# Splitting the last whole k tile of the experts' first product into two rounded parts

**Trace summary.** One profiled execution on the slowest core, in us unless ns is written; L12 is line 12 of the kernel. 1 busy time (PEld: TensorE's weight loads), 2 busy tenths in 40 slices (PEclk: granted clock), 3 DMA queues, 4 the chain that ended last, 5 costly groups with the idle time before them and its releaser, 6 DMA issues.

```text
span 2700.6 us, 29219 instructions
## 1 busy us (share of the span) xinstructions
PE 2514.6 (93%) x10970; PEld 1861.8 (69%) x10970; DVE 1829.0 (68%) x2580; ACT 1378.7 (51%) x1896; POOL 108.5 (4%) x52
## 2 busy tenths in 40 slices
PE   5998788988969999999999999999989999998889
PEld 3443344566856777777777777777769978776667
DVE  5347863566547888888888888888873366526663
ACT  3432223343335667676666677666655442325672
POOL 0000000000002000000000000000240000000000
PEclk8989888998988999999999999999989999999999
DMA  7310020154446999999999999999982332331210
GB/s 247 94 63 1 0 63 16 32 187 153 161 131 253 368 375 368 375 370 372 367 376 369 375 367 375 367 373 374 413 333 80 108 110 80 92 101 63 78 63 32
DMA packets 197124, 575.44 MB, mean 213 GB/s; under 512 B 14792, under 2 KB 114248, under 8 KB 161712
## 3 DMA queue, kind: packets, MB, share of 16 engines
q1 hardware_dynamic: 176720, 516.55, 52.9%
q10 hardware_dynamic: 13344, 31.77, 3.1%
q0 software_dynamic: 6912, 25.17, 2.4%
HBM read 552.99 MB, written 20.47 MB: 212 GB/s over the span
## 4 chain that ended last, share of the span: by engine, by line
PE 83%; DVE 9%; ACT 3%; DMA 2%; issue 2%; ACTq 0%; DVEq 0%
PE bank L139 19%; PE bank L1879 12%; PE bank L1884 12%; PE bank L1881 12%; PE bank L472 7%; PE bank L1906 4%; PE bank L147 3%; PE bank L2947 2%; PE bank L1398 2%; PE bank L1399 2%; PE bank L1400 2%; PE bank L1892 1%; PE bank L432 1%; PE bank L1159 1%; DVE work L999 1%
## 5 line engine op out<-in xcount | busy, mean ns | idle before, releaser
L1997 DVE TENSOR_TENSOR rounded_ring<-ring,rounded 128x1024 fp32r<-128x1024 f32 x448 | 524.1, 1218 | 12.3 <-ACT rounded L1991 8.1
L1879 PE MATMUL bank<-rounded 128*128 128x512 f32 x1408 | 458.3, 407 | 2.9 <-ACT rounded L1991 2.9
L1991 ACT ACTIVATE rounded<-ring 128x1024 fp32r<-128x1024 f32 x448 | 438.9, 1061 | 3.0 <-DMA ring<-in_w_dn 2.4
L1881 PE MATMUL bank<-rounded 128*128 128x512 f32 x1408 | 435.8, 391 | 0.0
L1879 PEld LDWEIGHTS bank<-rounded 128*128 128x128 f32 x1408 | 258.3, 189 | 76.5 <-issue 19.6
L1881 PEld LDWEIGHTS bank<-rounded 128*128 128x128 f32 x1408 | 265.2, 188 | 57.3
L1997 DVE TENSOR_TENSOR rounded_end<-work,rounded 128x1024 fp32r<-128x1024 f32 x256 | 296.0, 1217 | 2.6 <-ACT rounded L1991 2.6
L1884 PE MATMUL bank<-rounded_ring,rounded 128*128 128x512 f32 x896 | 278.1, 392 | 5.3 <-DVE rounded_ring L1997 5.3
L1991 ACT ACTIVATE rounded<-work 128x1024 fp32r<-128x1024 f32 x256 | 250.0, 1057 | 5.1 <-DMA work<-in_w_dn 5.1
L139 PE MATMUL bank<-h_hi,w_hi 128*128 128x512 f32 x512 | 209.6, 409 | 15.2 <-DVE h_lo L2679 9.8
L2644 DVE TENSOR_TENSOR w_lo<-ring,w_hi 128x1024 fp32r<-128x1024 f32 x100 | 117.9, 1220 | 144.5 <-ACT w_hi L2635 144.4
(11 more groups left out here) (411 smaller groups left out, 3980.6 us busy)
## 6 DMA issues: line engine op xcount, KB each, us to landing
ring<-in_w_gu SPq DMA_DIRECT2D x192, 1024.0 KB, 7.1
work<-in_w_gu SPq DMA_DIRECT2D x64, 1024.0 KB, 6.5
work<-in_w_dn SPq DMA_DIRECT2D x64, 1024.0 KB, 6.8
ring<-in_w_dn SPq DMA_DIRECT2D x64, 1024.0 KB, 7.3
ring<-in_a_w_in SPq DMA_DIRECT2D x24, 1024.0 KB, 5.2
ring<-in_w_in SPq DMA_DIRECT2D x20, 1024.0 KB, 5.4
work<-in_w_ada SPq DMA_DIRECT2D x18, 1024.0 KB, 5.0
expert_rows<-work ACTq DMA_DIRECT2D x31, 512.0 KB, 8.0
```

The costliest lines, as they stand in the source:

```text
L1879: pe.matmul(bank[:, :], lo, w_hi[:, n * 512:(n + 1) * 512], start=first, stop=False)
L1881: pe.matmul(bank[:, :], hi, w_hi[:, n * 512:(n + 1) * 512], start=False, stop=False)
L1991: act.activation(e_w_hi[h % E_HALVES], w, ACT.Copy).then_inc(S["e_hi"], 1)
L1997: dve.tensor_tensor(w_lo, w, e_w_hi[h % E_HALVES].bitcast(F32), ALU.subtract).then_inc(S["e_lo"], 1)
```

**Timings so far.**

| before | |
|---|---|
| time, median of 3 runs | 2704.57 us (2701.99 to 2705.44) |
| the profiled execution: its own time, its span | 2702.58 us, 2700.6 us |
| TensorE (PE) matmuls, weight loads (PEld) | busy 93%, 69% of the span |
| VectorE (DVE), ScalarE (ACT), GpSimd (POOL) | busy 68%, 51%, 4% |
| granted TensorE clock, mean | 0.959 |
| chain of waits, by engine | PE 83%, DVE 9%, ACT 3%, DMA 2%, issue 2% |
| chain of waits, the lines of the experts' matmuls | L1879 12%, L1881 12%, L1884 12%, L1906 4%, L1892 1% |
| rounding one half on ScalarE (L1991) | 704 times, mean 1061 or 1057 ns |
| the rest of one half on VectorE (L1997) | 704 times, mean 1218 or 1217 ns |
| one expert, 1500.92 to 1537.68 and 1537.68 to 1574.46 us | 36.76 and 36.78 us; DVE busy 31.07, ACT 25.23 and 25.24 |

**Computes.**

```python
def run_block(args):                       # one expert, up to 128 tokens
    toks, e = args
    xb = h_pad[toks]                       # 128 x 1024
    gu = xb @ w_gu[e] + b_gu[e]            # first product, w_gu[e] is 1024 x 2048
    g, u = gu[:, :D_EXPERT], gu[:, D_EXPERT:]
    g = jnp.minimum(g, SWIGLU_LIMIT)
    u = jnp.clip(u, -SWIGLU_LIMIT, SWIGLU_LIMIT)
    act = (u + 1.0) * (g * jax.nn.sigmoid(SWIGLU_ALPHA * g))
    return act @ w_dn[e] + b_dn[e]         # second product, w_dn[e] is 1024 x 1024
```

**Patch.** The constant `PLAIN`, the number of k tiles of a first product that stay whole, goes from 1 to 0, and its code is taken out. A first product then has 16 halves instead of 14. ScalarE and VectorE do ten halves instead of eight ahead of the turned tokens of the next expert, and the index of the expert after it follows two halves later.

```diff
-        PLAIN = 1
-        UP_HALVES, DOWN_HALVES = 2 * (DK - PLAIN), 8
+        UP_HALVES, DOWN_HALVES = 2 * DK, 8
...
         def plan_up(e):
             for k in range(DK):
-                free = (S["up_w"], PLAIN * e + k + 1) if k < PLAIN else (S["w_used"], up_half(e, k, 1) + 1)
-                plan(f"up{e}", io["w_gu"][0][e][k * P:(k + 1) * P, :].unsqueeze(1), 1, 2048, free)
+                plan(f"up{e}", io["w_gu"][0][e][k * P:(k + 1) * P, :].unsqueeze(1), 1, 2048, (S["w_used"], up_half(e, k, 1) + 1))
...
             for k in range(lo, hi):
-                w, arrived = chunk(f"up{e}", k)
-                if k < PLAIN:
-                    pe.wait_ge(*arrived)
-                    for n in range(4):
-                        ins = pe.matmul(psum[n][:, :], xeT[e % 2][:, k, :], w[:, 0, n * 512:(n + 1) * 512],
-                                        start=k == 0, stop=False)
-                    ins.then_inc(S["up_w"], 1)
-                    continue
                 for half in range(2):
-                    pe_half(pe, up_half(e, k, half), psum[2 * half:2 * half + 2], xeT_hi[e % 2][:, k - PLAIN, :],
-                            xeT_lo[e % 2][:, k - PLAIN, :], lower_chunk(f"up{e}", k)[:, 0, HALF * half:HALF * half + HALF], False)
+                    pe_half(pe, up_half(e, k, half), psum[2 * half:2 * half + 2], xeT_hi[e % 2][:, k, :],
+                            xeT_lo[e % 2][:, k, :], lower_chunk(f"up{e}", k)[:, 0, HALF * half:HALF * half + HALF], k == 0)
...
 def act_turned_tokens(act, e):
-                n = PLAIN if q == 0 else 0
-                if n:
-                    act.activation(xeT[e % 2][:, 0:n, :].rearrange(FLAT), bank[:, 0:n * P], ACT.Copy, scale=1.0
-                                   ).then_inc(*astep.up())
-                act.activation(xeT_hi[e % 2][:, 4 * q + n - PLAIN:4 * q + 4 - PLAIN, :].rearrange(FLAT), bank[:, n * P:], ACT.Copy
-                               ).then_inc(S["xeT_hi"], 1)
+                act.activation(xeT_hi[e % 2][:, 4 * q:4 * q + 4, :].rearrange(FLAT), bank[:, :], ACT.Copy).then_inc(S["xeT_hi"], 1)
...
-                act_upper(act, up_parts(e, 0, 8))
+                act_upper(act, up_parts(e, 0, 10))
                 if e + 1 < E:
                     act_turned_tokens(act, e + 1)
-                act_upper(act, up_parts(e, 8, UP_HALVES))
+                act_upper(act, up_parts(e, 10, UP_HALVES))
...
-                dve_lower(dve, up_parts(e, 0, 8))
+                dve_lower(dve, up_parts(e, 0, 10))
...
-                dve_lower(dve, up_parts(e, 8, 10))
+                dve_lower(dve, up_parts(e, 10, 12))
                 if e + 2 < E:
                     dve_index(dve, e + 2)
-                dve_lower(dve, up_parts(e, 10, UP_HALVES))
+                dve_lower(dve, up_parts(e, 12, UP_HALVES))
```

More of the change, by code:

```diff
@@ L173 @@
 hf log_mm hd_turn hd_copy top_sub top_exp top place_mm rows slot sh_dup sh_turn sh_row c_row h_row gate_one
-pick pick_mm idx xe0 xe1 xe_turn xeT_hi xeT gate_turn gate_copy b_dn_in xb_mm xb b_w_in b_w_raw b_w_hi b_w sel e_hi e_lo w_used up_w up_done
+pick pick_mm idx xe0 xe1 xe_turn xeT_hi xeT gate_turn gate_copy b_dn_in xb_mm xb b_w_in b_w_raw b_w_hi b_w sel e_hi e_lo w_used up_done
 silu clip acted a_turn aT_hi aT ye ye_out0 ye_out1
@@ L309, in build @@
         n_early, n_dense = first_chunk["z"], len(chunks)
-        PLAIN = 1
-        UP_HALVES, DOWN_HALVES = 2 * (DK - PLAIN), 8
+        UP_HALVES, DOWN_HALVES = 2 * DK, 8
         N_HALVES = UP_HALVES + DOWN_HALVES
         def up_half(e, k, half):
-            return (N_HALVES * e - DOWN_HALVES if e else 0) + 2 * (k - PLAIN) + half
+            return (N_HALVES * e - DOWN_HALVES if e else 0) + 2 * k + half
         def down_half(e, j, half):
@@ L1604, in build @@
         index = [room.take(P, 1, dt=I32) for _ in range(2)]
-        xeT = [room.take(P, PLAIN, P) for _ in range(2)]
         ye = [room.take(P, D) for _ in range(2)]
@@ L1614, in build @@
         split_room = Room(rounded)
-        xeT_hi, xeT_lo = ([split_room.take(P, DK - PLAIN, P) for _ in range(2)] for _ in range(2))
+        xeT_hi, xeT_lo = ([split_room.take(P, DK, P) for _ in range(2)] for _ in range(2))
         b_w = split_room.take(2 * E, 2 * D)
@@ L1975, in up_parts @@
             for i in range(lo, hi):
-                k, half = PLAIN + i // 2, i % 2
+                k, half = i // 2, i % 2
                 w, arrived = chunk(f"up{e}", k)
@@ L2015, in dve_turned_tokens @@
             for q in range(2):
-                n = PLAIN if q == 0 else 0
-                here = slice(4 * q + n - PLAIN, 4 * q + 4 - PLAIN)
+                here = slice(4 * q, 4 * q + 4)
                 dve.wait_ge(S["xeT_hi"], 2 * e + q + 1)
-                dve.tensor_tensor(xeT_lo[e % 2][:, here, :].rearrange(FLAT), psum[TURN["xe", 2 * e + q]][:, n * P:],
+                dve.tensor_tensor(xeT_lo[e % 2][:, here, :].rearrange(FLAT), psum[TURN["xe", 2 * e + q]][:, :],
                                   xeT_hi[e % 2][:, here, :].rearrange(FLAT).bitcast(F32), ALU.subtract).then_inc(S["xeT"], 1)
```

**Forecast.** TensorE was taken to set the pace in the experts' stage, at 36.78 us an expert. The sum was 2704.6 + 81 (handover) + 49 (clock) = 2835 us, range 2803 to 2862 us, with chance 0.95 of slower.

**After the run.** Change in run time: +4.7%.

| | before | after |
|---|---|---|
| time, median of 4 runs | 2704.59 us (2701.99 to 2705.44) | 2831.78 us (2826.54 to 2833.87) |
| ratio to the kernel before | 1 | 1.0469, 95% interval 1.0451 to 1.0487 |
| span of the profiled execution | 2700.6 us | 2829.4 us |
| mean granted clock | 0.959 | 0.943 |
| one expert, by the copy-out of its banks | 36.76 to 36.82 us | 41.04 to 41.09, then 40.95 or 40.96 us |

What follows compares the result with a forecast made beforehand.

Steps and rivals of the forecast that it cites:

- The handover, forecast 81 us: TensorE idle until ScalarE's first rounded half; 3.43 us cover gives almost nothing back, 2.72 us added: about 2.6 us, 31 experts.
- The clock, forecast 49 us: After the nearly 3 us TensorE idle, the granted clock falls: about 2.1 us lost in three experts of four.
- three idles elsewhere in the trace of before: TensorE idles pricing the clock: after 2.77 us, 1.7 us lost; after 4.1 us, 2.5 us lost; after 3.09 us, none.
- The idle called 3.09 us: One idle in the trace before the change, cited as leaving the granted clock at 1.00.
- VectorE does not lead: VectorE, busy 31.07 us of an expert's 36.78, gets 2.4 us more in a longer period, so does not set the pace.
- The way to the other side, 2682 us: If ScalarE's first half were ready by the turns' end, 32 x 0.71 us are saved; any faster result got chance 0.03.

**Why the prediction was right.**

The prediction was 2835 us (2803 to 2862), in two terms on top of 2704.6 us, and 2831.8 us was measured.

**Main cause.** At each handover TensorE could do the whole fp32 tile without ScalarE, and that was what kept it busy while ScalarE copied out two banks, rounded the turned activations and then the first weight half. With the tile split, TensorE stood idle for 2.88 us at each of 30 handovers and fell to half clock after it. With two weight halves rounded ahead of the handover, and the change otherwise as it is, the kernel took 2704.8 us instead of 2831.8; with three, 2685.5 us. With the kernel before only reordered, so that the whole tile came second, it took 2855.1 us although nothing more was split.

**The handover, forecast 81 us.** The step was: the split halves start no earlier than before, so the 3.43 us of the tile give almost nothing back and 2.72 us are added behind, about 2.6 us for each of 31 experts. The trace shows it: the first split half began 3.70 us behind the start of ScalarE's copy-out before and 3.72 us after. With TensorE kept at full clock by matmuls on constants in the idle, an expert took 39.45 us against 36.77 before, which is 2.68 us, and the kernel 2783.3 us, 78.7 us more than before. The step holds, with two small corrections. There are 30 such handovers, not 31: up to the one that leads to the third expert the change costs 0.1 us in all. And ScalarE's rounding is not the last wait there: VectorE's rest of the first half comes 0.44 us later still.

**The clock, forecast 49 us.** The step was a loss of 2.1 us in three handovers of four, which is 1.6 us on average, from three idles elsewhere in the trace of before. The sum is right, 48.5 us by the same run, and its two factors are not: the clock fell behind every one of the 30 idles, and the windows show 1.7 us lost each time (5.1 us at 0.67, or 10 us at 0.83). By the length of an expert it is 1.5 us; the difference between 1.7 and 1.5 was not traced. That the two errors cancel is luck: 30 x 1.7 is 51 us, 31 x 2.1 x 3/4 is 49 us. Nor does the length of an idle tell whether the clock falls. The idle called 3.09 us, behind which it stayed up, is one of the weight loads, and the idle at the changed kernel's handover is 3.09 us on the same measure (2.93 and 2.88 us on the matmuls). In the changed kernel with eight instead of ten halves rounded ahead of the turned tokens, the clock stayed up behind 10 of 30 idles of 2.88 us. The Trainium skill (TensorE: Matmul & The Clock Gate, section "HAM oscillation — how this bites in real kernels") describes a kernel that waits in each k tile and pays for the clock's return in each of them instead of once. The trace of the changed kernel agrees: 0.83 over the 10 us behind each of 30 idles.

**VectorE does not lead.** It was forecast to take 2.4 us more in a longer period and not to matter. With all rounding in place and three halves ahead, an expert took 36.04 us, and VectorE was busy 93% without holding up TensorE. The one wait of TensorE that it ends in the changed kernel is the 0.44 us at the handover.

**The way to the other side, 2682 us.** It was to open if the first rounded half were ready when the turns end. That condition is too weak. With two halves ready the kernel took 2704.8 us, as before the change: they last 2.7 us, the third came 0.3 us late and its rest 0.35 us later still. Three halves gave 2685.5 us, with 0.73 us less for an expert against the forecast 0.71.

**Not forecast, and open.** 5.5 us of the growth lie behind the experts' last copy-out, where the chain of the kernel after runs through gathers of expert rows and one of before does not. The kernels with halves rounded ahead have the same 5 us there, and the kernel with the idle filled has 2.9. The reordered kernel of before has none, and neither has the changed kernel with eight halves, in which every tile is split (686.3 us behind the last copy-out, against 686.1 before and 691.7 after). So the split alone does not make them. What does was not tried. In the last three intervals between copy-outs, on the other hand, the growth was only 5.2 us, where two handovers at 4.2 us would make 8.4. In the total these two departures partly cancel.

**What to carry to other kernels.**

Work that needs nothing from another engine has a value beyond its own price: before making it cheaper, look at what it covers. In the timeline, follow the other engine from the moment it is released to its first result; if the new work needs that result, the cover is lost and the whole chain joins the path. The gain of the cheaper work comes only if the results are prepared ahead, and enough of them: here 2.7 us of ready work gave back the loss, and 4.1 us gave the gain. An idle of some 3 us on TensorE is to be priced with its clock, here by 1.5 us on top of 2.7.

**What the hardware showed beside it.**

- The same idle of 2.88 us did not always cost the same clock. In the changed kernel the clock over the 10 us behind it was 0.83 at all 30 handovers, and 21 experts in a row took 40.95 or 40.96 us. In the kernel with the whole tile second, the periods repeated in fours: 41.5, 41.3, 42.7 and 41.6 us at first, with a clock of 0.83, 0.85, 0.69 and 0.83. In the changed kernel with eight halves it stayed at 1.00 behind 10 of 30. Over 10 us that is a loss of nothing, 1.7 us or 3.1 us. What decides between them is not shown.
- Half a clock can follow an idle with a delay: TensorE came back at 1547.92, did its first four matmuls at full speed, and was at half speed in those from 1549.09.
- Whole fp32 matmuls of 512 columns take 3.43 us for four, rounded ones 0.23 us each: twelve rounded ones in place of four whole ones are 0.71 us cheaper per k tile. The kernel with three halves ahead got 0.73 us an expert.
